# Order of the tail's norms, of the last partial products, and of the Hyena table loads in a four-block network kernel

## The edit

Five things are altered:

- In an FFN's last partial products, the chunk-31 part for bank (1, 0) moves ahead of the wait for the last hidden tiles, so that it stands before the parts that finish banks (0, 0) and (0, 1).
- In live tails behind an FFN, VectorE computes the reciprocal of token tile 0 right behind its variance, and no longer behind the gate multiplication of bank (1, 0).
- In the `ln_rms` tail each token tile goes through both norms before the next tile is begun; before, both tiles went through the first norm and then both through the second.
- `pe_warm` gets 24 more products in the middle of the `ln_rms` tail, and 12 products behind the last transposes of tails with no `nxt` (there were none).
- The eight tables of the Hyena stage are loaded from a block of their own ahead of the stage, and no longer from the sync engine's program inside it.

```diff
--- before.py
+++ after.py
@@ -256,9 +256,8 @@
                 pe.wait_ge(self.var_ready.sem, self.var_ready.base + 1)
                 nxt.tail.pe_spread(pe, 0)
             if t == 0:
-                self.pe_warm(core.ps[7][:, T + P:2 * T], 4 if nxt is not None else 16)
-        if nxt is not None:
-            self.pe_warm(core.ps[3][:, 0:P], 8)
+                self.pe_warm(core.ps[7][:, T + P:2 * T], (4 if nxt is not None else 16) + 24 * self.twice)
+        self.pe_warm(core.ps[3][:, 0:P], 8 if nxt is not None else 12)
 
     def pe_warm(self, place, n):
 
@@ -269,22 +268,19 @@
 
         core, nc, s = self.core, self.core.nc, self.s
         eps = core.ln_eps if self.centre else core.rms_eps
-        if self.twice:
-            for t in range(TT):
-                act.wait_ge(self.var_ready.sem, self.var_ready.base + t + 1)
-                nc.scalar.activation(s["root"][:, t:t + 1], s["mv"][:, t, 1:2], ACT.Sqrt, bias=eps)\
-                    .then_inc(self.root_ready.sem, 1)
-                act.wait_ge(self.rstd_ready.sem, self.rstd_ready.base + t + 1)
+        for t in range(TT):
+            act.wait_ge(self.var_ready.sem, self.var_ready.base + self.rounds * t + 1)
+            nc.scalar.activation(s["root"][:, t:t + 1], s["mv"][:, t, 1:2], ACT.Sqrt, bias=eps)\
+                .then_inc(self.root_ready.sem, 1)
+            if self.twice:
+                act.wait_ge(self.rstd_ready.sem, self.rstd_ready.base + 2 * t + 1)
                 nc.scalar.activation(self.x[:, t, :], self.x[:, t, :], ACT.Identity, scale=s["rstd"][:, t:t + 1],
                                      bias=s["nmr"][:, t:t + 1]).then_inc(self.first_unit.sem, 1)
-            eps = core.rms_eps
-        for t in range(TT):
-            n = t + 1 + TT * self.twice
-            act.wait_ge(self.var_ready.sem, self.var_ready.base + n)
-            nc.scalar.activation(s["root"][:, t:t + 1], s["mv"][:, t, 1:2], ACT.Sqrt, bias=eps)\
-                .then_inc(self.root_ready.sem, 1)
+                act.wait_ge(self.var_ready.sem, self.var_ready.base + 2 * t + 2)
+                nc.scalar.activation(s["root"][:, t:t + 1], s["mv"][:, t, 1:2], ACT.Sqrt, bias=core.rms_eps)\
+                    .then_inc(self.root_ready.sem, 1)
             if self.live:
-                act.wait_ge(self.rstd_ready.sem, self.rstd_ready.base + n)
+                act.wait_ge(self.rstd_ready.sem, self.rstd_ready.base + self.rounds * (t + 1))
                 for half in range(2 - t):
                     sl = slice(half * 512, half * 512 + 512)
                     nc.scalar.activation(self.normed[:, t, sl], self.x[:, t, sl], ACT.Identity, scale=s["rstd"][:, t:t + 1],
@@ -341,16 +337,11 @@
         step = Steps(dve, self.steps)
         gate_row = s["spread"][self.spread_row]
         dve.wait_ge(self.spread_copied.sem, self.spread_copied.base + 1)
-        between = self.live and not self.twice and self.order is BANK_ORDER
         for n, (t, half) in enumerate(self.order):
-            if self.twice and (t, half) == (1, 0):
-                self.dve_reciprocal(dve, 0, 1, True, step)
             sl = slice(half * 512, half * 512 + 512)
             signal, count = self.ready[n]
             dve.wait_ge(signal.sem, count)
             step(nc.vector.tensor_tensor(s["mix"][:, n % 2, :], core.ps[2 * t + half][:, :], gate_row[:, sl], ALU.mult))
-            if between and n == 2:
-                self.dve_reciprocal(dve, 0, 1, self.centre, step)
             step(nc.vector.tensor_tensor(x[:, t, sl], x[:, t, sl], s["mix"][:, n % 2, :], ALU.add))
             step(nc.vector.bn_stats(s["stats"][:, t, half, :], x[:, t, sl]))
             if n == 1 and first_of is not None:
@@ -358,23 +349,18 @@
             if half == 0:
                 continue
             self.dve_variance(dve, t, self.centre, step)
-            if self.twice and t == 0:
-                continue
             if self.twice:
-                self.dve_reciprocal(dve, 1, 2, True, step)
+                self.dve_reciprocal(dve, t, 2 * t + 1, True, step)
                 dve.wait_ge(self.rows_loaded.sem, self.rows_loaded.base + 32)
-                for u in range(TT):
-                    dve.wait_ge(self.first_unit.sem, self.first_unit.base + u + 1)
-                    step(nc.vector.tensor_tensor(x[:, u, :], x[:, u, :], s["rows"][:, 0, :], ALU.mult))
-                    step(nc.vector.tensor_tensor(x[:, u, :], x[:, u, :], s["rows"][:, 1, :], ALU.add))
-                    for h in range(2):
-                        last = nc.vector.bn_stats(s["stats"][:, u, h, :], x[:, u, h * 512:h * 512 + 512])
-                    step(last)
-                    self.dve_variance(dve, u, False, step)
-                    if u == 0:
-                        self.dve_reciprocal(dve, 0, 3, False, step)
-                self.dve_reciprocal(dve, 1, 4, False, step)
-            elif t == 1 or not between:
+                dve.wait_ge(self.first_unit.sem, self.first_unit.base + t + 1)
+                step(nc.vector.tensor_tensor(x[:, t, :], x[:, t, :], s["rows"][:, 0, :], ALU.mult))
+                step(nc.vector.tensor_tensor(x[:, t, :], x[:, t, :], s["rows"][:, 1, :], ALU.add))
+                for h in range(2):
+                    last = nc.vector.bn_stats(s["stats"][:, t, h, :], x[:, t, h * 512:h * 512 + 512])
+                step(last)
+                self.dve_variance(dve, t, False, step)
+                self.dve_reciprocal(dve, t, 2 * t + 2, False, step)
+            else:
                 self.dve_reciprocal(dve, t, t + 1, self.centre, step)
             if self.kind == "final":
                 dve.wait_ge(self.rows_loaded.sem, self.rows_loaded.base + 16)
@@ -530,11 +516,11 @@
         pe.wait_ge(hid_ready.sem, hid_ready.base + FFT - 2)
         part(1, 31, 0, 0, False)
         part(1, 31, 0, 1, False)
+        part(1, 31, 1, 0, False)
         pe.wait_ge(used.sem, first + at(32) + 1)
         pe.wait_ge(hid_ready.sem, hid_ready.base + FFT)
         part(0, 32, 0, 0, True).then_inc(tail.y_ready.sem, 1)
         part(0, 32, 0, 1, True).then_inc(tail.y_ready.sem, 1)
-        part(1, 31, 1, 0, False)
         part(0, 32, 1, 0, True).then_inc(tail.y_ready.sem, 1)
         part(1, 31, 1, 1, False).then_inc(self.multiplied.sem, 1)
         part(0, 32, 1, 1, True).then_inc(tail.y_ready.sem, 1)
@@ -2269,7 +2255,7 @@
 
 
 
-def hyena(core, h, b, z, loads):
+def hyena(core, h, b, z):
 
 
 
@@ -2282,8 +2268,8 @@
     nc, used, first, take = core.nc, core.used, core.taken, core.take
     raw, u, kp, km, ks, prod, zt, bw = (b[n] for n in ("raw", "u", "kp", "km", "kspec", "prod", "zt", "bw"))
     fwd, inv, hid, t1, t2 = b["hy_fwd"], b["hy_inv"], b["hidden"], b["t1"], b["t2"]
-    tables = take("inputs_loaded_ahead", 16 * len(loads))
-    loaded = tables.base + 16 * len(loads)
+    tables = core.counter("inputs_loaded_ahead")
+    loaded = tables.base
     raw_copied, padded, conv_done = take("hy_raw_copied", 12), take("hy_padded", 1), take("conv_done", 12)
     mlp_ready, mlp_steps, sine = take("hy_mlp_ready", 3), take("dve_steps", 18), take("hy_mlp_sine_done", 3)
     f_ready, windowed, f_steps = take("hy_filter_ready", 8), take("hy_windowed", 8), take("hy_filter_steps", 28)
@@ -2309,8 +2295,6 @@
     with core.block() as block:
         @block.sync
         def _(sp):
-            for dst, src in loads:
-                sp.dma_start(dst, src).then_inc(tables.sem, 16)
             core.load_ahead(sp)
 
         @block.tensor
@@ -2855,7 +2839,8 @@
                      hy_z=carve(T, parts=33), hy_w1=carve(64, parts=33), hy_w2=carve(64, parts=64), hy_w3=carve(64, parts=64),
                      hy_fwd=carve(TT, 2, T), hy_inv=carve(2, 2, T), hy_win=carve(TT, D), kp=carve(TT, D), km=carve(TT, D),
                      bw=carve(512))
-            hyena(core, hf, b, z, [(b[n], a[n]) for n in tables])
+            load(core, [], [(b[n], a[n]) for n in tables])
+            hyena(core, hf, b, z)
 
         with phase("late", 2048, False):
             y = carve(DT, T)
```

## What the kernel has to compute

```python
def swiglu(h, wi, wo):
    a, g = jnp.split(h @ wi, 2, axis=-1)
    return (a * jax.nn.silu(g)) @ wo

def post_norm_update(x, y, mod, j, g, b):            # blocks 1 and 2
    gate = mod[:, 3 * j + 2][:, None, :]
    return layer_norm(ALPHA * x + gate * y, g, b)

def modulate_2(x, gain, shift, scale):               # blocks 3 and 4
    return rmsnorm(x, gain) * (1 + scale) + shift
...
```

## The kernel as it stood

| what | value |
|---|---|
| time, median of 3 runs | 2311.18 us (2308.91 to 2319.74) |
| profiled execution | 2308.91 us, span 2306.7 us |
| TensorE matmul busy | 2181.9 us, 95% of the span |
| VectorE busy | 1557.2 us, 68% |
| ScalarE busy | 892.7 us, 39% |
| mean granted TensorE clock | 0.977 |
| matmuls L509 (last partial products), idle before them | 77.6 us busy, 0.0 us idle |
| VectorE L351 waiting for L509 | 11.2 us in 5 places, longest 2.5 us |

### Profiler output for the unedited kernel

The page is one execution under the profiler, slowest core; times in us unless marked ns, Lnnn a source line. Parts: engine busy times, 40 slices in busy tenths (PEclk is TensorE's granted clock), DMA queues, the critical chain, the costliest instruction groups (busy, mean ns, idle before and its releaser), DMA issues. The chain is left out here.

```text
span 2306.7 us, 37044 instructions
## 1 busy us (share of the span) xinstructions
PE 2181.9 (95%) x15720; PEld 1930.2 (84%) x15720; DVE 1557.2 (68%) x2326; ACT 892.7 (39%) x1262; POOL 0.2 (0%) x4
## 2 busy tenths in 40 slices
PE   7999999999999999999996999788899999999998
PEld 5899999877999999969995788687699985668997
DVE  4877877557887887858876445475677754657445
ACT  3444434226544544335343532442354321015432
POOL 0000000000000000000000000000000000000000
PEclk9999999999999999999998999989999998999999
DMA  9866688321788598618883112100178751204550
GB/s 396 316 253 220 274 312 318 135 92 51 284 326 313 234 356 325 267 57 333 325 314 136 55 56 92 55 4 2 66 286 317 306 198 60 91 1 166 197 193 37
DMA packets 65748, 450.79 MB, mean 195 GB/s; under 512 B 8024, under 2 KB 9241, under 8 KB 12697
## 3 DMA queue, kind: packets, MB, share of 16 engines
q1 hardware_dynamic: 65624, 449.09, 51.0%
HBM read 448.01 MB, written 1.05 MB: 195 GB/s over the span
## 5 line engine op out<-in xcount | busy, mean ns | idle before, releaser
L484 PEld LDWEIGHTS banks<-ffn_h_split,ffn_weights_split 128*128 128x128 f32 x7392 | 898.0, 192 | 13.1 <-DVE ffn_weights_split L559 4.7
L484 PE MATMUL banks<-ffn_h_split,ffn_weights_split 128*128 128x256 f32 x7392 | 902.5, 283 | 6.3 <-DVE ffn_h_split L580 6.3
L720 DVE TENSOR_TENSOR ffn_weights_split<-weight_ring,ffn_weights_split 128x2048 fp32r<-128x2048 f32 x224 | 512.5, 2288 | 238.3 <-ACT ffn_weights_split L626 238.3
L626 ACT CAST ffn_weights_split<-weight_ring 128x2048 fp32r<-128x2048 f32 x224 | 426.0, 1902 | 176.4 <-PE banks L499 166.5
L499 PE MATMUL banks<-ffn_weights_split,ffn_hidden_split 128*128 128x512 f32 x1512 | 356.7, 391 | 2.5 <-DVE ffn_hidden_split L657 2.5
L499 PEld LDWEIGHTS banks<-ffn_weights_split,ffn_hidden_split 128*128 128x128 f32 x1512 | 280.9, 189 | 59.0 <-DVE ffn_hidden_split L657 2.9
L594 ACT ACTIVATE ffn_arena<-banks 128x256 f32<-128x256 f32 x154 | 59.0, 383 | 500.8 <-PE banks L484 500.8
L680 DVE CUSTOM_DVE_ANT_0 weight_ring<-weight_ring,first_arena,cols 128x1024 f32<-128x1024 f32 x200 | 245.3, 1279 | 0.4 <-ACT first_arena L636 0.4
L889 PE MATMUL banks<-h,weight_ring 128*128 128x256 f32 x544 | 123.2, 386 | 3.8 <-PEq L84 3.8
L889 PEld LDWEIGHTS banks<-h,weight_ring 128*128 128x128 f32 x544 | 104.6, 193 | 25.4 <-issue 11.3
L664 DVE TENSOR_TENSOR ffn_arena<-banks,ffn_arena 128x256 f32<-128x256 f32 x154 | 64.7, 420 | 46.6 <-ACT ffn_arena L594 46.6
(11 more groups left out here) (346 smaller groups left out, 2168.3 us busy)
## 6 DMA issues: line engine op xcount, KB each, us to landing
weight_ring<-in_weights SPq DMA_DIRECT2D x407, 1024.0 KB, 5.0
first_arena<-in_norm_rows SPq DMA_DIRECT2D x12, 512.0 KB, 6.7
first_arena<-in_c_rows SPq DMA_DIRECT2D x4, 512.0 KB, 11.5
h<-in_ctx SPq DMA_DIRECT2D x1, 1024.0 KB, 17.0
first_arena<-in_x SPq DMA_DIRECT2D x1, 1024.0 KB
first_arena<-in_ctx_rows SPq DMA_DIRECT2D x1, 1024.0 KB
x<-in_x_rows SPq DMA_DIRECT2D x1, 1024.0 KB
recurrent_arena<-in_ctx SPq DMA_DIRECT2D x1, 1024.0 KB, 4.9
```

The lines of the kernel that those rows point to most:

```text
L484: last = nc.tensor.matmul(bank[:, half * T:half * T + T], w[:, x, sl], hs[:, k, y, :], start=(k == 0 and x + y == 0), stop=(k == DT - 1 an ...
L626: nc.scalar.copy(wsplit[:, c % S, 0, :], raw).then_inc(self.split_hi.sem, 1)
L720: nc.vector.tensor_tensor(wsplit[:, c % S, 1, :], core.wbuf[:, (self.first + at(c)) % NSLOT, :], wsplit[:, c % S, 0, :].bitcast(F32), ALU. ...
```

## A guess before measuring

TensorE, busy 95% of the span, waits at FFN ends for the serial chain that makes h; lengthening that chain or TensorE's work behind it moves the end. Terms 6.9 + 1.8 + 3.4 + 4.8 + 4.9 + 1.5 = +23.3 us; predicted 2333 us, range 2323 to 2341.

## Timing with the edit

The kernel now needs 0.93% more time.

The changed kernel took 2334.89 us in the median of four runs (2331.83 to 2336.04), against 2311.78 us before (2308.91 to 2319.74): a ratio of 1.0093 with an interval of 1.0065 to 1.0119, so 23 us slower.

A forecast was written before the change was run, and what follows sets the result against it.

The forecast's parts named there:

- Moved partial product: At FFN ends, six instructions ahead of the first bank delay it 1.39 us at 5 of 7 FFNs: +6.9 us.
- Reciprocal behind the variance: In five live tails, VectorE's 0.36 us idle time for the root, hidden before, becomes exposed: +1.8 us.
- Both norms per token tile: In the `ln_rms` tail, both 1.24 us ScalarE normalizations become exposed, with a root or so: +2.9 us.
- 24 identity products in that tail: In the `ln_rms` tail, 24 added warm products (48 instructions at 0.117 us) mostly fill waiting: +0.5 us.
- 12 identity products behind four tails: Behind the last transposes of four tails, they delay the next stage's start 1.2 us each, nothing won back: +4.8 us.
- Table loads in a block of their own: Before the Hyena stage, TensorE may start only after the block of loads; issues took 4.4 us, with barrier +4.9 us.
- Half clock at the Hyena start: At the Hyena start, TensorE idles about 5 us and its clock stands at 0.50 afterwards: estimated +1.5 us.
- The rival that the lower mean clock (0.968 for 0.977) is the whole cause: Whole kernel: TensorE's fallen clock alone explains the slowdown, 0.9%; the moved product alone costs about 0; no chance given.
- The strongest way out that was named: After tails, transfer-limited stages catch up and warm products keep full clock; some 5 us remain, 2316 us; chance of same 0.06.

## Looking back

### Why the prediction was right, and which of its terms were off

The prediction was 2333 us, one less than the 2334 us that its sum of +23.3 us gave; measured were 2334.89 us and +23.1 us. The main cause is the one that was forecast: the change lengthens the serial stretches at the ends of FFNs and at stage openings, where TensorE waits or the next stage waits for TensorE, while the work of VectorE and ScalarE stays the same. Its largest part is the moved partial product. With it alone VectorE's wait for the first finished bank grew from 11.2 to 18.0 us in the same five places, and the kernel took 0.25 to 0.55% longer. Term by term:

- **Moved partial product, forecast +6.9 us: 6.8 us.** The step held. TensorE never paused between the last products (11.07 us for 48 instructions), so there was no wait to fill, and six instructions ahead of the first bank delay it by 6 x 0.231 us. At the two FFNs that pass to another FFN VectorE comes late anyway and nothing is lost.
- **Reciprocal behind the variance, forecast +1.8 us: about 1.4 us.** With the order of norms and reciprocals alone, four tails lost 0.25 to 0.50 us each. The tail of the first FFN lost nothing. So five places were counted, and four count.
- **Both norms per token tile, forecast +2.9 us: VectorE's chain +2.9 us, the next block +2.2 us.** Both 1.24 us normalizations became exposed (VectorE idles 1.38 us for each). The rest was missed: in the kernel before, the last transposes were held up by identity products until 1.3 us after their rows were ready, so VectorE's chain was not the whole path. The 2.2 us are those of the order of norms alone, where the last transposes ran at half clock (1.97 us for eight instructions); in the whole change without its identity products they took 1.18 us, and the next block came 1.7 us later.
- **24 identity products in that tail, forecast +0.5 us, as they "fill waiting mostly": +1.2 us in the changed kernel.** There the 80 instructions end at 1257.86 us, and the last transposes start at 1257.69 us, while the normalized rows were ready at 1256.38 us. The price hangs on the order of the norms: in the old order the same 24 products cost 6.2 us, since the second transposes are due 4.7 us after the first there, and 11.3 us in the new one. The step said nothing of that condition.
- **12 identity products behind four tails, forecast +4.8 us with "nothing is won back": 1.1 us per opening, 4.3 us, and a little may be won back.** Without them TensorE idles 1.90 us at the attention's opening; in three of six executions of kernels without them its clock fell there, and the first chunk took 8.83 us instead of 7.14 us. In neither of the two with them (0.30 us idle) did it. I had read "the clock was full there" from one execution. The two terms of identity products measure 5.5 us together (5.7 us when the traces of the changed kernel with and without them are matched), 5.3 us were forecast; leaving them all out took 5.7 us off its median, with intervals that overlap (1.0055 to 1.0082 against 1.0065 to 1.0119).
- **Table loads in a block of their own, forecast +4.9 us: +4.8 us at the start of the stage.** All engines wait for eight DMA issues of the sync engine. The Trainium skill, in "DMA: Bandwidth & Descriptors", Rules for kernel authors, advises to issue a DMA early, compute, and wait on its semaphore late; the kernel before did so, and the trace agrees, since a wait of all engines for the issue alone costs 4.8 us.
- **Half clock at the Hyena start, forecast +1.5 us: 2.9 us in the changed kernel's trace, 1.6 us with the block alone.** The cause held: with TensorE multiplying during the block the loss was 0 in the trace. The size was too small for the changed kernel and varies between executions: TensorE's granted clock was 0.50 for the first 5.8 us of the projections in the changed kernel and for the first 3.2 us with the block alone, and half of that was lost. A long idle stretch is not needed for it: with the order of the norms alone, without the load block and with 1.90 us of idle time, the first Hyena chunk lost 1.7 us as well. The Trainium skill, in "TensorE: Matmul & The Clock Gate", Part 1, says that the throttled clock is the default state and activity releases it; at this place these runs agree, and at the Hyena filter products, where TensorE was busy and stayed at 0.50, they do not.
- **Not in the sum: -1.6 us before the first FFN's end and +4.9 us in the recurrent stage.** The change touches neither. The recurrent stage took from 0.7 us less to 1.8 us more in the traces of the six experiments, one of which holds the whole change but the identity products (0.0 us). In the changed kernel's trace the stage has the same 3751 matmul instructions as before with 5.4 us more busy time, at a mean granted clock of 0.91 where it was 0.92. So the 4.9 us are a loss of clock, and most of it is taken for variation between executions, though no run isolates an influence of the identity products on it.

Measured in this way the terms give 6.8 + 1.4 + 2.2 + 1.2 + 4.3 + 4.8 + 2.9 = 23.6 us against the 23.3 us forecast: the reciprocals, the norms and the products behind the tails were forecast 0.4, 0.7 and 0.5 us too high, the products inside the tail and the clock 0.7 and 1.4 us too low. That these misses cancel is luck, and so is part of the agreement of the medians, as runs of the kernel before alone spread over 13 us. The remaining +3.3 us of the 26.9 us between the two profiled spans belong to no term. The shares come from matched traces and not from medians: the medians of the four parts alone lie 12.4, 5.7, 7.7 and 13.2 us above the kernel before, 39 us together. Some 5 us of the excess is the price of the 24 products in the old order; the rest is not fully explained, though these executions lost clock in stages that their edits do not touch. The rival that the lower mean clock (0.968 for 0.977) is the whole cause falls: with the moved partial product alone the kernel was slower by 5.8 to 12.7 us, and one execution of the changed kernel had a mean clock of 0.977 and took 2331.83 us, still 20 us more than before.

The strongest way out that was named, that later stages are limited by transfers and catch up, did not occur: by matched instructions what was lost at an FFN's end or an opening in the changed kernel was still lost at the kernel's end, and delays shrank in other runs only where the clock differed.

### What to carry to other kernels

Where the last product of a stage ends in several buffers and a serial chain starts on the first, finish the first buffer first; moving other work ahead of it pays only if the trace shows a pause there to be filled. Products that merely keep TensorE busy are on the critical path as soon as they stand before work that becomes due while they run, so their price must be taken from when the next real work is due, under the order of work that will hold. A setup block in which one engine issues transfers makes all engines wait for the issuing; keep such issues inside the program of a stage that computes meanwhile.

### What the runs showed of the hardware that was not expected

- Being busy did not bring the clock back. In the kernel before, TensorE was busy for all of 1912.8 to 1919.9 us with products of 64 rows and stood at 0.50 throughout; the eight instructions took 7.19 us, and 3.70 us in the run with the busy load block, where the clock was 1.00. The products of 128 rows behind them also ran at 0.50 until 1925.2 us. Why the clock stayed low there is open.
- At places where the programs are the same, the clock falls in some executions and not in others: 1.69 us at the attention's opening, 1.5 to 1.7 us in the Fourier stage, up to 6.7 us at the Hyena filters and around them. With the load block and a busy TensorE, six of ten runs had a mean clock of 0.978 to 0.980 and took 2308.37 to 2311.78 us, though the Hyena stage of this program starts 5 us later in its trace; the 33 runs of before beside them ranged from 2307.2 to 2320.59 us. The Trainium skill, in "TensorE: Matmul & The Clock Gate", Part 1, says that warm-up varies from run to run, depending on where in the activity monitor's window the first matmul lands. These runs agree that it varies, and at places inside the kernel; they do not show the phase. So one trace is not enough to say that a clock is full at a place.
